# The four parts of the feed-forward: one behind another in the program instead of a loop on the engines

## The chip, the core and the metric

The kernel runs on one NeuronCore of a Trainium2 chip. The metric is the device time of one execution in microseconds (us); of several runs the median counts. The core has a matrix engine (PE, TensorE), three engines for element-wise work (DVE or VectorE, ACT or ScalarE, POOL or GpSimd), an engine that here issues the DMAs and clears semaphores (SP, SyncE), and 16 DMA engines. Each engine runs its own stream of instructions, and the streams meet only at semaphores and barriers. PE's clock has two levels in this trace, 2.4 GHz (granted clock 1.00) and 1.2 GHz (0.50).

## What is computed

The reference is a two-layer first block (layer norms, four kinds of attention, a gated projection), followed by a second block (dilated attention, an RWKV mixer, and a feed-forward). The change touches only the feed-forward at the very end:

```python
        h = rms_norm(x, norm_ffn_pre[l]) * (1.0 + sc2) + sh2
        f = jnp.square(jax.nn.relu(h @ w_ff1[l])) @ w_ff2[l]
        x = (x + gt2 * rms_norm(f, norm_ffn_post[l])).astype(x.dtype)
```

There are 1024 tokens, D = 1024, and the hidden layer has 4096 columns. Everything is float32.

## The kernel before

A float32 product is made of three products of halves: each operand is rounded to a high part, and the rest is its low part (`split_gemm`, whose matmul is line 208, in the order high times high, high times low, low times high). One step of a product is therefore three matmuls of 128x128 by 128x512.

The kernel is a row of stages. A stage is a `Stage` object with its own semaphores and one `nc.Block()`, in which each engine has its function. Each block ends with a barrier of all five engines: every engine drains (DRAIN), POOL gathers the arrivals and releases all (EVENT_SEMAPHORE). In the trace these carry the line of the `with nc.Block()` statement's code: L3992 for the stage ahead of the feed-forward (`mix_out`), L4153 for a part of the feed-forward, L75 for the block in `loop_edge`. PE's own sequencer rows are listed under PEld. Semaphores are cleared by SP. In a straight line of stages this is done at the start of the next stage's block (`clear_previous`, L70); at the edge of an engine loop it can't be, since the same semaphores are used by the next pass, so `loop_edge` (from L73) adds a block in which SP clears them (L66 and L135) while the others wait, and a second barrier (L75).

The feed-forward cuts the hidden layer in four parts of 1024 columns (`PARTS = 4`). `ffn_part` writes one part: 16 groups of 24 matmuls for the upward product (a group is one tile of 128 hidden columns and one half of the tokens), ReLU on ACT (L4281), square and split on DVE and ACT (L4225, L4277, L4220), then 32 groups of 12 matmuls for the downward product, whose sums are added to `f` by DVE (L4237 copies in the first part, L4239 adds in the others). That is 384 + 384 = 768 matmuls of a part. In the first part 42 of them are done ahead, in `mix_out`. PE's groups of the downward product use all eight PSUM banks, and the last DVE step of a part reads the bank that PE's last matmul filled.

The weights of a part are eight chunks of 1 MB, `ffn_weights_value`, in two buffers. SP issues the load of a chunk when PE has used the chunk two before it (`chunk_used`). POOL rounds each (L3959) and makes the low part (L3961). The loads of the next part's chunks 0 and 1 stand at the end of a part: chunk 0 behind PE's group 24 of the downward product, chunk 1 behind its last, group 32, that is when PE is done with the part.

The program before holds the first part, a loop body (`nc.Fori`, L4306) that runs twice, and the last part. So a part is left three times for the next, at three edges: from the first part into the loop, from the loop's end back to its start, and out of the loop. At each edge there are two barriers with the clears between them, and a register step and a branch at the last two (L4306).

Of the kernel before, what the change touches and what calls it, by code (L numbers as in the profile page):

```python
# [72 lines left out]
def loop_edge(k, weights=()):  # L73

    with k.nc.Block() as block:  # L75
        @block.sync
        def _(sp):
            if k.stages:
                k.stages[-1].clear_now(sp)
            for w in weights:  # L80
                w.clear(sp)
    while k.stages:
        k.stages.pop(0).scope.close()
# [2108 lines left out]
def second_block(k, a, out):  # L2192
    nc = k.nc
    w_in = a["w_in_2"][0].rearrange("(kt p) c -> p kt c", p=P)
    with ExitStack() as own:
# [11 lines left out]
        with ExitStack() as merged_scope:  # L2207
            oat_at = k.next_place()
            oat = k.sb("attention_out_channel_major", [P, 2, S], ctx=merged_scope)
            with ExitStack() as att_scope:  # L2210
                windows(k, a, w_in, mod, oat, att_scope)
            ort_at = k.next_place()
            k.x_two = k.sb("x_residual_two", [P, NT, D], ctx=merged_scope)
            assert ort_at == k.early.h_high_at
            wr_at = k.next_place()
            assert wr_at == k.early.pair_weights_at
            k.sb("pair_weights_place", [P, 2, 2, KT, P], ctx=merged_scope)
            merged_at = k.next_place()
            gates = Gates(k, w_in, oat_at, wr_at, merged_at)
            with ExitStack() as rwkv_scope:  # L2220
                rwkv(k, a, w_in, vec, oat, gates, rwkv_scope)
            assert merged_at == k.next_place()
            merged = k.sb("merged_channel_major", [P, KT, S], ctx=merged_scope)
            w_out = a["w_out_2"][0].rearrange("(kt p) c -> p kt c", p=P)
            branches(k, a, post, post_at, oat, merged, gates, w_out)
            ffn = FeedForward(k, a, oat_at, ort_at, wr_at, merged_at)
            mix_out(k, ffn, merged, gates, mod, post[:, 0, :])
            feed_forward(k, ffn, post[:, 1, :], out)
# [1892 lines left out]
def feed_forward(k, ffn, post, out):  # L4121


    nc = k.nc
    PARTS = 4
    f, x = k.x_two, ffn.x
    h_high, h_low, hid_high, hid_value, hid_low = ffn.h_high, ffn.h_low, ffn.hid_high, ffn.hid_value, ffn.hid_low
    w_high, loaded, weights, back = ffn.w_high, ffn.loaded, ffn.weights, ffn.back

    def ffn_part(part, which):  # L4130
        first, last = which == "first", which == "last"
        st = Stage(k, f"ffn_{which}_part")
        names = ("weights_rounded", "weights_split", "up_done", "down_done", "moved", "squared", "rounded",
                 "hidden_split", "added")
        wrounded, wsplit, up_done, down_done, moved, squared, rounded, split, added = (st.sem(n) for n in names)
# [6 lines left out]
        def chunk_used(eng, c):  # L4142

            if c < 4:
                eng.wait_ge(up_done, 4 * (c + 1))
            else:
                eng.wait_ge(down_done, NT * (c - 3))
# [5 lines left out]
        with nc.Block() as block:  # L4153
            @block.sync
            def _(sp):
                if first:
                    st.clear_previous(sp)
                    for s in ffn.sems_before:
                        sp.sem_clear(s)
                for c in range(2, 8):  # L4160
                    chunk_used(sp, c - 2)
                    ffn.load(sp, part, c)
                    if last and c == 5:

                        sp.dma_start(x[:], k.x_home).then_inc(back, 16)
                if not last:
                    chunk_used(sp, 6)
                    ffn.load(sp, part + 1, 0)
                    chunk_used(sp, 7)

                    sp.sem_clear(loaded[1])
                    ffn.load(sp, part + 1, 1)
                else:
                    tokens = out[0].rearrange("(t p) d -> p t d", p=P)
                    for t in range(NT):
                        sp.wait_ge(x_ready, t + 1)
                        sp.dma_start(tokens[:, t, :], x[:, t, :]).then_inc(x_away, 16)
                    sp.wait_ge(x_away, 16 * NT)

            @block.gpsimd  # L4180
            def _(pool):
                for c in range(1, 8 if last else 9):
                    pool.wait_ge(loaded[c % 8], 16)
                    if c >= 2:
                        chunk_used(pool, c - 2)
                    ffn.split_chunk(pool, c, wrounded, wsplit, c)
# [87 lines left out]
            def _(act):  # L4274
# [10 lines left out]
                if last:  # L4285
# [7 lines left out]
                    def root(t):  # L4293
                        act.wait_ge(out_mean, t + 1)
                        nc.scalar.activation(rms[:, t, 0:1], rms[:, t, 0:1], ACT.Sqrt).then_inc(out_root, 1)  # L4295
# [3 lines left out]
                    for t in range(NT):  # L4299
                        square(1, t)  # L4300
                        root(t)
        if not last:
            loop_edge(k, [SemaphoreGroup(loaded[:1] + loaded[2:] + (ffn.away if first else []))])

    ffn_part(0, "first")
    with nc.Fori(1, PARTS - 1) as part:  # L4306
        ffn_part(part, "middle")
    ffn_part(PARTS - 1, "last")


# [28 lines left out]
```

## Time and profile before

| | |
|---|---|
| median of 3 runs | 3971.34 us (3970.75 to 3974.9) |
| profiled execution, its own time | 3972.07 us |
| its span | 3970.3 us |
| PE busy | 3698.7 us, 93% of the span |
| DVE, ACT, POOL busy | 1727.8, 1153.5, 711.9 us |
| mean granted clock of PE | 0.970 |

The span is from the first instruction to the last in the profiled execution; 1.8 us of its time lie outside. The views that are used are the page (busy time of each engine), the timeline (instructions in order of time), the waits, the stretches (busy time and granted clock in a window), the lines' own instructions, and the DMA view.

### The profile page before, as it was taken

The page shows a single profiled execution, that of the slowest core. Times are in us where ns is not written, and L with a number is a line of the kernel's source. Part 1 is how long each engine was busy: PE and PEld are TensorE (multiplying, and loading weights), DVE is VectorE, ACT ScalarE, POOL GpSimd, SP SyncE. Part 2 cuts the span into 40 slices and gives each one's busy share as a digit, 9 for nine tenths or more (in the row PEclk, how much of TensorE's full clock was granted, in tenths as well). Part 3 has the DMA queues.
Part 4 walks back from the last instruction along what each step waited for, and adds up shares of the span by engine and source line. Part 5 has one row for each costly group of instructions (what it writes and reads, how often), then busy time and mean ns, then how long its engine had stood idle before and what let it go on. Part 6 is the DMA issues. An engine that isn't in the chain of part 4 may idle for free. (4 is left out here: it accounts for less than half of the span.)

```text
span 3970.3 us, 67451 instructions
## 1 busy us (share of the span) xinstructions
PE 3698.7 (93%) x29462; PEld 2799.6 (71%) x29462; DVE 1727.8 (44%) x3002; ACT 1153.5 (29%) x2208; POOL 711.9 (18%) x248
## 2 busy tenths in 40 slices
PE   6899998998999999899889999998999999999998
PEld 5664667886655678779667777776687468787876
DVE  6645546446455454521764545544003252323133
ACT  2436333014363331201644444343110121101011
POOL 2110004121100031221011111110322022323221
PEclk9999899999998999999899999999999999999999
DMA  4121101211211012212110000000222211111112
GB/s 153 53 87 44 60 16 60 87 64 65 75 58 46 22 53 97 108 43 75 51 35 24 25 25 31 25 24 18 82 69 77 85 43 53 43 47 49 42 54 106
DMA packets 190181, 225.67 MB, mean 57 GB/s; under 512 B 20990, under 2 KB 168000, under 8 KB 187080
## 3 DMA queue, kind: packets, MB, share of 16 engines
q1 hardware_dynamic: 189896, 221.47, 16.9%
q8 instruction: 227, 3.72, 0.4%
q14 instruction: 58, 0.48, 0.0%
HBM read 188.89 MB, written 32.56 MB: 56 GB/s over the span
## 5 line engine op out<-in xcount | busy, mean ns | idle before, releaser
L193 POOL CAST weights_high<-weights_value 128x2048 fp32r<-128x2048 f32 x34 | 66.7, 1962 | 1258.9 <-DMA weights_value<-in_w_in_dram 999.1
L208 PE MATMUL banks<-h_high,weights_high 128*128 128x512 f32 x608 | 242.5, 399 | 8.1 <-PEq L830 5.1
L208 PE MATMUL banks<-h_high,weights_low 128*128 128x512 f32 x608 | 239.8, 394 | 0.0
L208 PE MATMUL banks<-ffn_in_high,ffn_weights_high 128*128 128x512 f32 x512 | 205.0, 400 | 7.8 <-PEq L75 7.5
L208 PE MATMUL banks<-ffn_in_low,ffn_weights_high 128*128 128x512 f32 x512 | 204.0, 398 | 0.0
L208 PE MATMUL banks<-ffn_in_high,ffn_weights_low 128*128 128x512 f32 x512 | 203.6, 398 | 0.0
L4281 ACT ACTIVATE hidden_value<-banks 128x512 f32<-128x512 f32 x64 | 38.3, 599 | 556.7 <-PE banks L208 556.6
L208 PE MATMUL banks<-ffn_weights_high,hidden_high 128*128 128x512 f32 x512 | 199.2, 389 | 0.0
L208 PE MATMUL banks<-ffn_weights_low,hidden_high 128*128 128x512 f32 x512 | 199.2, 389 | 0.0
L208 PE MATMUL banks<-ffn_weights_high,hidden_low 128*128 128x512 f32 x512 | 199.2, 389 | 0.0
L208 PE MATMUL banks<-h_high_again,pair_weights_high 128*128 128x512 f32 x384 | 179.4, 467 | 7.1 <-PEq L2318 7.1
L3959 POOL CAST ffn_weights_high<-ffn_weights_value 128x2048 fp32r<-128x2048 f32 x32 | 60.7, 1895 | 632.4 <-DMA ffn_weights_value<-in_w_ff_dram 418.7
L195 POOL TENSOR_TENSOR weights_low<-weights_value,weights_high 128x2048 fp32r<-128x2048 f32 x34 | 161.2, 4741 | 2.7
L4225 DVE TENSOR_TENSOR hidden_value<-hidden_value 128x512 f32<-128x512 f32 x64 | 65.1, 1018 | 215.1 <-ACT hidden_value L4281 215.1
L208 PE MATMUL banks<-weights_high,mixed_high 128*128 128x256 f32 x512 | 148.7, 290 | 8.4 <-PEq L2038 8.4
L208 PE MATMUL banks<-h_split_low,pair_weights_high 128*128 128x512 f32 x384 | 152.5, 397 | 0.0
L850 PE MATMUL banks<-keys,queries 64*128 64x512 f32 (+3 forms) x512 | 107.5, 535 | 48.3 <-ACT attention_scratch L968 42.8
L3961 POOL TENSOR_TENSOR ffn_weights_low<-ffn_weights_value,ffn_weights_high 128x2048 fp32r<-128x2048 f32 x32 | 151.7, 4740 | 2.6
L208 PE MATMUL banks<-h_high_again,pair_weights_low 128*128 128x512 f32 x384 | 150.3, 391 | 0.0
L208 PE MATMUL banks<-weights_high,h_high 128*128 128x256 f32 (+1 forms) x512 | 145.6, 284 | 1.9 <-PEq L625 1.9
L208 PE MATMUL banks<-weights_low,mixed_high 128*128 128x256 f32 x512 | 146.9, 287 | 0.0
L208 PE MATMUL banks<-weights_high,second_low 128*128 128x256 f32 (+1 forms) x512 | 145.7, 284 | 0.0
(481 smaller groups left out, 9158.3 us busy)
## 6 DMA issues: line engine op xcount, KB each, us to landing
ffn_weights_value<-in_w_ff_dram SPq DMA_DIRECT2D x32, 1024.0 KB, 5.4
weights_value<-in_w_in_dram SPq DMA_DIRECT2D x24, 1024.0 KB, 5.3
attention_scratch<-in_ada_w_dram SPq DMA_DIRECT2D x12, 1024.0 KB, 5.3
pair_weights_value<-in_w_in_dram SPq DMA_DIRECT2D x24, 512.0 KB, 3.9
ndow_weights_value<-in_w_in_dram SPq DMA_DIRECT2D x10, 1024.0 KB, 5.2
weights_value<-in_w_out_dram SPq DMA_DIRECT2D x8, 1024.0 KB, 5.4
gates_value<-in_w_in_dram SPq DMA_DIRECT2D x16, 512.0 KB, 4.8
first_mixed<-in_ada_w_dram SPq DMA_DIRECT2D x6, 1024.0 KB, 5.2
```

The costliest lines, as they stand in the source:

```text
L193: nc.gpsimd.tensor_copy(high, value).then_inc(rounded, 1)
L195: nc.gpsimd.tensor_tensor(low, value, high, ALU.subtract).then_inc(done, 1)
L208: mm = nc.tensor.matmul(out, x, y, start=(first and i == 0 and j == 0), stop=(last and i == n - 1 and j == 2))
L850: mm = nc.tensor.matmul(slot(e, at + done, size), q(p, e, t), key(p, e, done * P, (done + size) * P), start=True, stop=turned_part is None)
L3959: nc.gpsimd.tensor_copy(high[:], value[:]).then_inc(rounded, 1)
L3961: nc.gpsimd.tensor_tensor(low[:], value[:], high[:], ALU.subtract).then_inc(split, 1)
L4225: nc.vector.tensor_tensor(place(hid_value, g), place(hid_value, g), place(hid_value, g), ALU.mult).then_inc(squared, 1)
L4281: nc.scalar.activation(place(hid_value, g), k.bank(g % 4), ACT.Relu).then_inc(moved, 1)
```

## The change

`ffn_part` is called four times from the program, so that the four parts stand one behind another. The block with the second barrier, its clears and the loop's register steps are gone. Each part has semaphores under its own name, and SP clears those of the part before at the start of each part (`clear_previous`, as between other stages). The semaphores that tell of landed weights are no longer cleared between parts, they count on: part number `part` waits for `16 * (part + 1)`. The loop's loads took their place in memory from a register; now it is a constant.

```diff
-        st = Stage(k, f"ffn_{which}_part")
+        st = Stage(k, f"ffn_part_{part}")
...
             def _(sp):
+                st.clear_previous(sp)
                 if first:
-                    st.clear_previous(sp)
                     for s in ffn.sems_before:
                         sp.sem_clear(s)
...
                     chunk_used(sp, 7)
-
-                    sp.sem_clear(loaded[1])
                     ffn.load(sp, part + 1, 1)
...
                 for c in range(1, 8 if last else 9):
-                    pool.wait_ge(loaded[c % 8], 16)
+                    pool.wait_ge(loaded[c % 8], 16 * (part + 1))
...
-        if not last:
-            loop_edge(k, [SemaphoreGroup(loaded[:1] + loaded[2:] + (ffn.away if first else []))])
 
     ffn_part(0, "first")
-    with nc.Fori(1, PARTS - 1) as part:
+    for part in range(1, PARTS - 1):
         ffn_part(part, "middle")
     ffn_part(PARTS - 1, "last")
```

What this does to SP's program at the edge from the first part into the second, before the change (`ISA` rows of L4171, L66, L135 and L70 are semaphore clears, the branches of L4153 and L76 leave and enter a block, and `ffn_weights_value` are the two buffers of loaded weights):

```order
L3942 DMA ffn_weights_value_30583<-in_w_ff_2_dram 128x8x256
L4171 ISA
L3942 DMA ffn_weights_value_30584<-in_w_ff_2_dram 128x8x256
L4153 UNCONDITIONAL_BRANCH
L76 UNCONDITIONAL_BRANCH
L66 ISA x9
L135 ISA x9
L75 UNCONDITIONAL_BRANCH
L4306 UNCONDITIONAL_BRANCH
L4154 UNCONDITIONAL_BRANCH
L3942 ISA
L3942 DMA ffn_weights_value_30583<-in_w_ff_2_dram 128x8x256
```

And at the same place after it:

```order
L3942 DMA ffn_weights_value_30583<-in_w_ff_2_dram 128x8x256
L3942 DMA ffn_weights_value_30584<-in_w_ff_2_dram 128x8x256
L4153 UNCONDITIONAL_BRANCH
L4154 UNCONDITIONAL_BRANCH
L70 ISA x9
L3942 DMA ffn_weights_value_30583<-in_w_ff_2_dram 128x8x256
```

The clear of L4171 ahead of the last load is gone, the 18 clears between two barriers are gone, and 9 clears stand now behind the one barrier, ahead of the load of the part's chunk 2.

PE's program where the loop's body ended and the last part began, before (-) and now (+), or unmarked where both have it (the matmuls are the last of a downward product and the first of an upward one):

```order
 L208 MATMUL banks<-ffn_weights_high_30582,hidden_low 128x512
 L4153 UNCONDITIONAL_BRANCH
-L4306 REGISTER_ALU
-L4306 COMPARE_AND_BRANCH
-L4188 UNCONDITIONAL_BRANCH
+L4186 UNCONDITIONAL_BRANCH
 L208 MATMUL banks<-ffn_in_high,ffn_weights_high_30581 128x512
 L208 MATMUL banks<-ffn_in_low,ffn_weights_high_30581 128x512
```

The register step and the conditional branch are gone, and the matmuls on both sides are the same. Behind the last part of before, PE's program is longer by one part (12848 rows against 12081), since the loop's body stands there twice.

## Rows read from the trace of the kernel before

**Rows 1.** The page, section 1: busy us (share of the span) xinstructions
```profile
PE 3698.7 (93%) x29462; PEld 2799.6 (71%) x29462; DVE 1727.8 (44%) x3002; ACT 1153.5 (29%) x2208; POOL 711.9 (18%) x248
```

**Rows 2.** Stretches, PE, first three parts: window, length, busy (instructions), clock, DMA share, GB/s
```profile
3243.87:3410.97 167.10, 167.10 (x726) 1.00 0.14 45
3413.42:3591.87 178.45, 178.45 (x768) 0.99 0.15 47
3594.47:3772.89 178.42, 178.42 (x768) 0.99 0.14 46
```

**Rows 3.** PE's waits in the feed-forward: engine, line, waited for; total us, times, longest
```profile
PE banks L208 <- PEq L75: 7.5, 3, 2.6
```

**Rows 4.** Timeline at the edges: start, us, instruction, count, [idle before, releaser]
```profile
3410.59 0.39 PE L208 MATMUL banks<-ffn_weights_high,hidden_low 128*128 128x512 f32 x1
3411.01 0.69 DVE L4237 COPY x_residual_two<-banks 128x512 f32<-128x512 f32 x1 [2.03 <-PE banks L208]
3411.07 0.37 SPq L3942 DMA_DIRECT2D ffn_weights_value<-in_w_ff_dram  x1
3413.42 0.75 PE L208 MATMUL banks<-ffn_in_high,ffn_weights_high 128*128 128x512 f32 x1 [2.44 <-PEq L75]
...
3594.47 0.80 PE L208 MATMUL banks<-ffn_in_high,ffn_weights_high 128*128 128x512 f32 x1 [2.59 <-PEq L75]
...
3775.32 0.78 PE L208 MATMUL banks<-ffn_in_high,ffn_weights_high 128*128 128x512 f32 x1 [2.43 <-PEq L75]
```

**Rows 5.** Lines L4153, L66, L135, L75 at the first edge: count, ns min/median/max, first to last start
```profile
L4153 DVEq DRAIN  x1: 725/725/725, 3411.0 to 3411.0; - x1
...
L4153 PEldq EVENT_SEMAPHORE  x1: 51/51/51, 3411.9 to 3411.9; - x1
...
L66 SPq EVENT_SEMAPHORE_RANGE_CLEAR  x9: 25/25/30, 3412.0 to 3412.4; - x9
...
L135 SPq EVENT_SEMAPHORE_RANGE_CLEAR  x9: 25/30/30, 3412.5 to 3412.9; - x9
...
L75 PEldq EVENT_SEMAPHORE  x1: 51/51/51, 3413.2 to 3413.2; - x1
```

**Rows 6.** Edge with one barrier, `mix_out` to first part: PE's release (L3992), its next matmul
```profile
L3992 PEldq EVENT_SEMAPHORE  x1: 51/51/51, 3243.8 to 3243.8; - x1
...
3243.87 0.47 PE L208 MATMUL banks<-ffn_in_high,ffn_weights_high 128*128 128x512 f32 x1 [0.30 <-PEq L3992]
```

**Rows 7.** Line L4306, PE's sequencer: the loop's branch
```profile
L4306 PEldq COMPARE_BRANCH  x2: 76/154/232, 3594.2 to 3775.2; - x2
```

**Rows 8.** Stretches, PE: the first matmuls of each part
```profile
3413.42:3416.91 3.49, 3.49 (x8) 0.51 0.70 241
3416.91:3420.40 3.49, 3.49 (x16) 1.00 0.00 0
3594.47:3597.92 3.45, 3.45 (x8) 0.52 0.70 238
3775.32:3778.79 3.47, 3.47 (x8) 0.52 0.75 254
```

**Rows 9.** Two shorter waits of PE elsewhere: timeline, and the stretches behind them
```profile
31.08 0.39 PE L208 MATMUL banks<-h_high,weights_forget_high 128*32 128x512 f32 x1 [1.78 <-DVE second_low L1488]
...
875.50 0.39 PE L208 MATMUL banks<-h_high,weights_forget_high 128*32 128x512 f32 x1 [1.81 <-DVE first_low L1488]
...
31.00:34.00 3.00, 2.92 (x13) 1.00 1.11 388
...
874.00:878.00 4.00, 2.50 (x11) 1.00 0.00 0
```

**Rows 10.** Timeline, POOL: low part of the second part's chunk 1
```profile
3418.54 4.62 POOL L3961 TENSOR_TENSOR ffn_weights_low<-ffn_weights_value,ffn_weights_high 128x2048 fp32r<-128x2048 f32 x1
```

**Rows 11.** DMA queues: the page; part one; the loop's second pass (its only queue)
```profile
q8 instruction: 227, 3.72, 0.4%
...
q8 instruction: 6, 0.10, 0.2%
...
q1 hardware_dynamic: 6041, 8.15, 13.8%
```

## The prediction

> **What bounds the kernel now.** I began with the page: PE is busy for 3698.7 us of the span, 93% [rows 1], so the first question is whether PE ever stands in the part that the change touches. The stretches of the feed-forward say no inside a part: in each of the first three parts PE is busy for the whole of its window, 167.10 us with 726 matmuls, 178.45 and 178.42 us with 768 [rows 2]. The reader is to see that busy equals length there. So nothing that the change does to SP, POOL or DVE inside a part can speed it up, and only what keeps PE from working at the edges can be won. PE's waits say that this is one kind of wait, L75, three times, 7.5 us in all [rows 3]. L75 is the second barrier, the one in the loop's edge.
>
> The timeline at the edges gives each: PE is idle for 2.44, 2.59 and 2.43 us [rows 4]. The instructions of the barrier lines take the first one apart [rows 5]. PE's last matmul runs from 3410.59 to 3410.98. DVE copies its bank from 3411.01 to 3411.70 [rows 4], and its drain of 0.725 us ends at about 3411.75. PE leaves the first barrier at 3411.9. Then SP clears 18 semaphores, from 3412.0 to 3412.9 and a little, and PE leaves the second barrier at 3413.2 [rows 5]; its matmul starts at 3413.42. So about 0.9 us of the wait belong to the last copy and the first barrier, 1.3 us to clears and second barrier, and 0.2 us to what follows.
>
> There is a second loss behind the wait. The first eight matmuls of the second part take 3.49 us at a granted clock of 0.51 (1.2 GHz for nearly all of it), and the next sixteen take as long at 1.00 (2.4 GHz) [rows 8]. Both other edges look the same, eight in 3.45 and 3.47 us [rows 8]. PE stood for 2.4 to 2.6 us ahead of each. This is also why the windows of 178.4 us have a mean clock of 0.99 [rows 2].
>
> **The change, part by part.**
>
> *Second barrier, clears, loop steps (removed).* What is left between the parts is the first barrier. DVE's last copy has to be done before it, and it isn't touched. For what follows one barrier, the nearest row is the edge from `mix_out` to the first part, which is of the new kind: PE leaves the barrier at 3243.8 and its matmul starts at 3243.87 [rows 6]. I take 0.1 us. At the first edge PE then starts at 3411.9 + 0.1 = 3412.0 (3412.02 with what the rounding hides), which is 1.05 us behind the end of its last matmul instead of 2.44. The other edges have the same chain: DVE's last step (here an add of 0.69 us) and one barrier, so I take 1.05 there too. The gain in idle time is 1.39 + 1.54 + 1.38 = 4.3 us. The second edge gives more since the branch back takes PE 232 ns, against 76 ns where the loop is left [rows 7].
> The bounds of the remaining wait: not under the 0.30 us of the edge where no engine was late [rows 6], and not over what it is now, 2.44. I take 1.05, since DVE's copy is as long as it was.
>
> *The clock.* In the first part, which had no such fall, a matmul takes 167.10 / 726 = 0.230 us [rows 2], so eight take 1.84 us. Now they take 3.49, 3.45 and 3.47 us [rows 8]. The loss is 1.65 + 1.61 + 1.63 = 4.9 us. It goes if a wait of 1.05 us does not bring the clock down. Waits of 1.78 and 1.81 us ahead of dense matmuls left it at 1.00 in the stretches behind them [rows 9]; waits of 2.43 to 2.59 us brought it down three times in three [rows 4, 8]. At 1.05 us, on the near side of both kept ones, I count the whole 4.9 us as won; the other end is none of it.
>
> *Nine clears at the start of each part (moved).* They stood in the edge; they now stand on SP ahead of its load of chunk 2. Nine take 0.5 us (the first nine of the edge start from 3412.0 to 3412.4 [rows 5]). That load waits for PE to have used chunk 0 anyway, four groups of 24 matmuls or 96 x 0.230 = 22.1 us into the part. Cost: nothing; without this cover 0.5 us.
>
> *The load of the next chunk 1.* It is issued when PE is done with the part, at 3411.07 [rows 4], and its low part is done at 3418.54 + 4.62 = 3423.2 [rows 10]. PE needs it at its fifth group. Now that is 3412.0 + 22.1 = 3434.1, some 3 us earlier in relation to the load than before. 11 us are left. So this is what is late next, and it isn't late. The load starts a little earlier, since the clear of L4171 and, in the loop, the register steps for its address are gone; this earns nothing, as DVE's drain, not SP, comes last at the barrier.
>
> *Fetching the code.* The loop's body stands in the program twice, so its second copy has to be fetched. In the part that runs straight (the first) the instruction queue moved 6 packets, while in the loop's second pass no instruction packet is seen at all, the data queue is the only one [rows 11]. So six fetches are new. From the page, 227 packets took 0.4% of 16 engines' span [rows 11], 0.004 x 16 x 3970 / 227 = about 1.1 us of one DMA engine each. Their cost to PE is nothing by the first part, where PE was busy for all of 167.10 us while it fetched as many [rows 2, 11]. The other end is that PE stands for each; see the rivals.
> The Trainium skill (Runtime: NRT & Kernel Launch, section on instruction fetch mechanics) says that the instruction memory is a queue filled in order, with nothing kept that would serve a loop, so by that rule the loop's second pass fetches what straight code does and the new fetches are none. The row differs, no packet in that pass. The sum is the same by both, 0.
>
> The same section says that a taken branch to a target outside the window held forces a fetch and a stall, which is why full unrolling is preferred. What this trace shows is 232 against 76 ns, so 0.16 us at one edge; by the rule a whole fetch would be won there.
>
> *Sum.* 4.3 + 4.9 = 9.2 us. The profiled execution has 3972.07 us, a span of 3970.3 and 1.8 us around it, which nothing here touches: it would become 3962.9. The profiled one lies 0.7 us over the median of the runs; against the median the forecast is 3971.34 - 9.2 = 3962.1 us, 0.23% less.
>
> **The rivals.**
>
> *A, the clock falls all the same.* The waits stay at 1.05 us, and the clock falls behind one, two or all three. Each costs 1.6 us: 3963.7, 3965.4, or with all three 3967.0, a gain of 4.3 us. For it: the trace has no wait of about 1 us between two dense stretches of such matmuls to compare with, and 2.43 us was enough each time. Against it: the two waits of 1.8 us.
>
> *B, fetches stall PE (slower).* The instruction packets for the second copy come late, with PE waiting at each. Place: the third part, six times. If each wait is 1.1 us, the length of a fetch, this is 6.7 us, and 3968.8 comes out. It turns to slower when a stall costs over 9.2 / 6 = 1.5 us; a stall of 2.4 us would also bring the clock down, 2.4 + 1.6 = 4.0 us each, 24 us in all, 3986, and slower than before by 15. Against it: no idle time in the first part with as many fetches, which is why I give it little.
>
> *C, another wait takes the place of the second barrier.* POOL, SP or ACT would come to the barrier late, or PE would wait for what the clears had covered. Then 3971.3 stays. In the trace SP's load is issued by 3411.44 and ACT has nothing to do there, while DVE's drain ends last; little speaks for it. That the second barrier is still there is excluded by the program: PE's rows have nothing between L4153 and its matmul but the branch into the block.
>
> **How the numbers follow.** About 0.2% (7.9 us, so 3963.4) is what a measurement of this kernel can tell from no change. The forecast gets 0.81, rival A 0.11 (all of it within 0.2%), B 0.04 (three quarters of it slower, the rest within), C 0.04 (within). The forecast itself lies only 1.3 us beyond that line. The runs of before lie from 0.6 us below their median to 3.6 above, so I put 0.17 of its 0.81 within 0.2% and 0.64 faster. This gives faster 0.64, same 0.17 + 0.11 + 0.01 + 0.04 = 0.33, slower 0.03. The range: the low end is a wait of 0.6 instead of 1.05 us at each edge (1.4 us) and 0.6 us of scatter, 3960.2; the high end is rival A with all three falls, 3967.0. Left out are B, C and a run far off, together under 0.2.
>
> **What would show it.** PE's waits in the feed-forward: three for L4153 instead of L75, each near 1.05 us, none of another kind; over 1.3 us would show a step missed in the barrier. The first eight matmuls of each part in 1.84 us at a clock of 1.00; at 0.5 it is A. The second and third part busy for all of their window, now 176.8 us for 768 matmuls (178.45 - 1.62); idle time inside the third, with q8 packets beside it, is B. The DMA view of the third part with six instruction packets. The forecast is wrong if the span falls by under 8 or over 10.5 us.

## The result, and the profile after

| | before | after |
|---|---|---|
| median, with the first runs | 3970.75 us (7 runs, 3966.51 to 3974.9) | 3960.03 us (7 runs, 3954.54 to 3964.72) |
| all runs of this study, but the single one beside `e5` to `e8` | 3970.56 us (68 runs, 3962.92 to 3978.69) | 3961.59 us (25 runs, 3951.02 to 3967.13) |
| span of the first profiled execution | 3970.3 us | 3957.7 us |

The ratio of the first runs is 0.9973, with a 95% interval from 0.9963 to 0.9983. So the changed kernel is faster by 0.27%, and the forecast was 0.23%. (The ratios, here and below, are not the quotients of the medians beside them; they differ from these by up to 0.0005.) The measured 3960.03 us lie 0.2 us below the low end of the range, 3960.2: the range was missed, narrowly. The 12.6 us between the two spans are neither number, and the experiments had to say why.

First the waits of PE in the feed-forward (engine, line, waited for; total us, times, longest), the answer to [rows 3]:

```profile
PE banks L208 <- PEq L4153: 3.1, 3, 1.1
PE banks L208 <- PEq L3992: 0.3, 1, 0.3
```

L75 with 7.5 us is gone. L4153, the barrier at the end of a part, stands in its place with 3.1 us. The timeline at the three edges (start, us, instruction, count, [idle before and its releaser]) answers [rows 4]:

```profile
3406.99 0.39 PE L208 MATMUL banks<-ffn_weights_high,hidden_low 128*128 128x512 f32 x1
3407.41 0.37 SPq L3942 DMA_DIRECT2D ffn_weights_value<-in_w_ff_dram  x1
3407.42 0.69 DVE L4235 COPY x_residual_two<-banks 128x512 f32<-128x512 f32 x1 [2.03 <-PE banks L208]
3408.43 0.47 PE L208 MATMUL banks<-ffn_in_high,ffn_weights_high 128*128 128x512 f32 x1 [1.05 <-PEq L4153]
...
3586.38 0.47 PE L208 MATMUL banks<-ffn_in_high,ffn_weights_high 128*128 128x512 f32 x1 [1.04 <-PEq L4153]
...
3764.33 0.47 PE L208 MATMUL banks<-ffn_in_high,ffn_weights_high 128*128 128x512 f32 x1 [1.05 <-PEq L4153]
```

The reader is to see 1.05, 1.04, 1.05 instead of 2.44, 2.59, 2.43, and 0.47 us for the first matmul instead of 0.75: the clock is up. DVE's copy is as long as before. The barrier's own rows at the first edge (line, sequencer, count, ns min/median/max, first to last start) are the answer to [rows 5]:

```profile
L4153 DVEq DRAIN  x1: 725/725/725, 3407.4 to 3407.4; - x1
...
L4153 PEldq EVENT_SEMAPHORE  x1: 51/51/51, 3408.3 to 3408.3; - x1
```

PE leaves the barrier at 3408.3 and its matmul starts at 3408.43. The stretches of PE (window, length, busy (matmuls), clock, DMA share, GB/s) answer [rows 2] and [rows 8]: the first eight matmuls of the second part, then that part and the two others.

```profile
3408.43:3410.37 1.94, 1.94 (x8) 1.00 0.86 225
...
3408.43:3585.33 176.90, 176.90 (x768) 1.00 0.15 48
3586.38:3763.28 176.90, 176.90 (x768) 1.00 0.15 48
3764.33:3941.23 176.90, 176.90 (x768) 1.00 0.21 75
```

Eight in 1.94 us at 1.00 instead of 3.49 at 0.51, and a part in 176.90 us instead of 178.45. The third part, whose code has to be fetched now, is busy for all of its window as well. Its DMA queues (packets, MB, share), the answer to [rows 11]:

```profile
q1 hardware_dynamic: 6270, 8.39, 14.7%
q8 instruction: 6, 0.10, 0.2%
```

Six instruction packets are there, and PE did not stand for one of them.

So much for the edges. What the feed-forward gained is best read from its first matmul to the end of the span, before and after (the same columns, each from its own trace):

```profile
3243.87:3970.30 726.43, 702.42 (x3030) 0.98 0.17 55
```

```profile
3240.27:3957.70 717.43, 697.82 (x3030) 0.99 0.17 56
```

This is 9.0 us less: 4.6 us of busy time (the clock) and 4.4 us of idle time. The remaining 3.6 us of the spans' 12.6 lie ahead of 3240.27, where nothing was changed.

### The profile page after: what moved, and what is told of

Read it like the earlier page. It is cut to its first block and busy times, and to the rows that moved or that the text cites. A ratio compares the mean times of both kernels' runs of the same rounds, so it can differ in the third digit from the quotient of the medians.

```text
span 3957.7 us, 67331 instructions
## 1 busy us (share of the span) xinstructions
PE 3693.3 (93%) x29462; PEld 2793.7 (71%) x29462; DVE 1733.6 (44%) x3002; ACT 1154.9 (29%) x2208; POOL 710.9 (18%) x248
```

## The experiments

Theory S says that all beyond the 9 us at the edges is scatter of the part ahead of the feed-forward; its rival T, that the whole program became faster. Theory E says that the barrier with its clears made the gain and the loop did not. Theory C is on the clock: it falls behind long waits and not behind those of 1 us.

### The two kernels again

`e1_before_again` is the kernel before, unchanged, timed against itself.

> The kernel before, unchanged, timed against itself, to see the scatter that an unchanged kernel has. Theory S (the 1.5 us by which the result went beyond the forecast of 9.2 us is scatter of the runs, not work at the edges): the ratio's interval contains 1, single runs spread over some 8 us (7 runs of before: 3966.5 to 3974.9), and the profile's time up to the feed-forward's first matmul (3243.87 us in the first trace) differs by up to 3 us from it, while from there to the end it has 726.4 us, to 0.5 us. Rival T (the changed program is faster ahead of the feed-forward too, where its trace is 3.6 us shorter): this trace reaches the feed-forward within 1 us of 3243.87, and single runs stay within 3 us.

Measured: 3972.0 us (11 runs, 3965.45 to 3978.69) against 3970.08 (29 runs, 3962.92 to 3977.53), ratio 1.0001 [0.9992, 1.0010]. `e2_after_again` and `e9_after_more` are the changed kernel, unchanged.

> The changed kernel again. Theory S: 9.0 us faster than before at the feed-forward (the trace gives 717.4 us from the feed-forward's first matmul to the end instead of 726.4), so a ratio near 0.9977 when more runs are taken; the first matmul of the feed-forward lies anywhere within 3 us of the trace before. Rival T: the first matmul of the feed-forward is again at 3240.3 us, to 1 us, 3.6 us ahead of before, and the ratio is near 0.9968.

> The changed kernel for the third time, to pool its runs with those of before. Theory S (the work at the edges gives 8.9 us, all beyond it is scatter ahead of the feed-forward): from the feed-forward's first matmul to the end 717.5 us, to 0.2 us, as in its two traces; the pooled median lies 8 to 10 us under before. Rival T (the whole program is faster by 10.7 us or more): the pooled difference stays at 10.7 us or over.

Measured: 3961.59 us (7 runs), ratio 0.9974 [0.9962, 0.9985], and 3962.53 us (11 runs) against 3970.72 (21 runs), ratio 0.9979 [0.9970, 0.9988]. The stretch from the feed-forward's first matmul to the end, in `e1_before_again`, `e2_after_again` and `e9_after_more`:

```profile
3245.35:3971.64 726.29, 702.29 (x3030) 0.98 0.17 55
```

```profile
3243.45:3960.94 717.49, 697.82 (x3030) 0.99 0.16 56
```

```profile
3247.87:3965.33 717.46, 697.80 (x3030) 0.99 0.17 56
```

The times from the feed-forward's first matmul on repeat to 0.2 us: 726.4 and 726.3 against 717.4, 717.5 and 717.5. The time at which its first matmul starts does not repeat. In the twelve traces of this study, whose programs are alike up to there, it lies between 3237.04 and 3247.87 us. The third trace of the changed kernel is the latest of all, so the 3.6 us of the first one were luck. Theory S holds and rival T falls. The scatter is larger than was expected: the starts lie up to 6.8 us from the 3243.87 of the first trace, where 3 us were expected, and the 11 runs of `e1` spread over 13 us, where 8 were. The pooled medians differ by 9.0 us (3970.56 and 3961.59, 0.23%); that this agrees with the traces to a tenth is luck too, the means of the same runs differ by 9.7 us.

What scatters can be seen in part. `e6` (below) has the earliest first matmul of all, 3237.04, and `e7`, on the same chip, a late one, 3245.58. Between the same two matmuls ahead, number 2000 and number 4000, they took (the same columns):

```profile
399.34:756.19 356.85, 324.76 (x2002) 0.97 0.17 57
```

```profile
396.69:759.73 363.04, 332.83 (x2003) 0.94 0.17 56
```

In the slower one PE was granted less clock, and 6.2 of the 8.5 us arose there. But the clock is not the whole of it: of the 3.6 us between the first traces of the two kernels, PE's busy time ahead of the feed-forward makes only 0.8 (2996.3 and 2995.5 us), and its idle time the other 2.8 (247.6 and 244.8 us). Where that idle time arose stays open.

### Straight parts, but with the two barriers

`e3_straight_two_barriers` is the kernel before with one edit in the loop (and a name):

```diff
-        st = Stage(k, f"ffn_{which}_part")
+        st = Stage(k, f"ffn_part_{part}")
...
-    with nc.Fori(1, PARTS - 1) as part:
+    for part in range(1, PARTS - 1):
```

> The parts stand one behind another as in the changed kernel, but each edge keeps its second block with the 16 to 18 clears and the second barrier. It undoes the barrier part of the change and keeps the straight code. Theory E (all of the gain comes from the second barrier with its clears, the loop itself costs next to nothing): PE stands 2.3 to 2.45 us at each edge, the first eight matmuls of each part take 3.4 to 3.5 us at half clock, and the time is within 1 us of before; against before only the branch back is saved, 0.2 to 0.5 us. Rival L (the loop, its branch and its register steps, made the wait): PE stands about 1.1 us and most of the 9 us is won.

Measured: 3968.67 us (11 runs, 3965.86 to 3978.42), ratio 1.0001 [0.9992, 1.0010]. PE's first matmuls of the parts two to four, and the stretches of 3.50 us behind them:

```profile
3413.32 0.70 PE L208 MATMUL banks<-ffn_in_high,ffn_weights_high 128*128 128x512 f32 x1 [2.31 <-PEq L75]
...
3594.38 0.77 PE L208 MATMUL banks<-ffn_in_high,ffn_weights_high 128*128 128x512 f32 x1 [2.62 <-PEq L75]
...
3774.98 0.58 PE L208 MATMUL banks<-ffn_in_high,ffn_weights_high 128*128 128x512 f32 x1 [2.19 <-PEq L75]
...
3413.32:3416.82 3.50, 3.50 (x9) 0.51 0.68 238
3594.38:3597.88 3.50, 3.50 (x9) 0.53 0.58 205
3774.98:3778.48 3.50, 3.50 (x9) 0.53 0.73 255
```

The medians differ by 1.4 us, where 1 was expected, but the interval of the ratio has room for both. The waits are 7.1 us in all, against 7.5 with the loop, and the clock fell behind each. From the feed-forward's first matmul to the end it takes 726.07 us, 0.4 us less than the first trace of before and 0.2 less than the second. So writing the loop out straight saved 0.2 to 0.4 us of the 9.0, and the second barrier with its clears, and the clock behind it, cost the other 8.6. Theory E holds, and rival L, by which the waits would fall to 1.1 us, does not. Two waits lie outside the 2.3 to 2.45 us that were expected: 2.19 us at the third edge, and 2.62 us at the second, longer than in the loop. SP's clears show why the second is so long:

```profile
L66 SPq EVENT_SEMAPHORE_RANGE_CLEAR  x9: 25/30/31, 3592.8 to 3593.3; - x9
...
L135 SPq EVENT_SEMAPHORE_RANGE_CLEAR  x7: 25/30/31, 3593.7 to 3594.0; - x7
```

Nine clears go from 3592.8 to 3593.3, and the next begins at 3593.7, where one every 0.06 us was the rule. SP stood for some 0.3 us between two clears. Without this stop, as an estimate, the straight parts would have saved 0.5 to 0.7 us instead of 0.2 to 0.4. `e8`, below, has 15 clears at its second and third edge, and waits of 2.60 and 2.13 us there; one gap of 0.37 us lies between its clears at the second edge (3592.24 to 3592.61), so it is the same kind at the same edge. No instruction packet moved in either gap; the next one is seen 2.5 us behind it in both traces. Whether SP waited for code is therefore not shown, and the cause of the stop stays open. In the changed kernel no clears stand between PE and its work, and nothing waits for SP there.

### A chosen wait at each edge

Four kernels are the changed one with a second, nearly empty block between the parts. For the first:

```diff
+    idle = k.sem("ffn_idle")
+
+    def pause(clears):
+        with nc.Block() as block:
+            @block.sync
+            def _(sp):
+                for _ in range(clears):
+                    sp.sem_clear(idle)
+
     ffn_part(0, "first")
-    for part in range(1, PARTS - 1):
-        ffn_part(part, "middle")
+    pause(0)
+    ffn_part(1, "middle")
+    pause(6)
+    ffn_part(2, "middle")
+    pause(12)
     ffn_part(PARTS - 1, "last")
```

> The changed kernel with a second block between the parts, in which SP clears one unused semaphore 0, 6 and 12 times at the three edges. It doubles the barrier alone and then adds a chosen wait. A clear takes about 0.056 us (18 of them from 3412.0 to 3413.0 in the trace before) and a second barrier alone 0.35 us, so PE should stand 1.4, 1.7 and 2.1 us. Theory C (the clock falls only behind waits longer than those of 1.8 us that left it alone elsewhere): the first two edges keep the clock at 1.00, eight matmuls in 1.84 us; the third is between what the traces know. Rival A (any wait of over 1 us can bring the clock down, and the changed kernel was lucky in where its waits lay): one of the first two edges shows eight matmuls in 3.4 us.

> The same with 12, 0 and 6 clears, so that each length of wait lies at another place: PE should stand 2.1, 1.4 and 1.7 us. Theory C: the edges of 1.4 and 1.7 us keep the clock; that of 2.1 us as in the run before. Rival A: the fall goes with the place and not with the length, so another edge falls than by theory C.

> The same with 6, 12 and 9 clears: 1.7, 2.1 and 1.9 us. Theory C: 1.7 us keeps the clock. 1.9 and 2.1 us tell where between 1.8 us (kept) and 2.4 us (fell) it turns, or whether it falls only sometimes there.

> The same with 9, 15 and 15 clears: 1.9, 2.3 and 2.3 us. Theory C: the two of 2.3 us fall as in the kernel before, eight matmuls in 3.4 to 3.5 us and so 1.6 us lost at each; 1.9 us as in the run before this one. Rival A: no difference between 1.9 and 2.3 us.

Their single times, 3963.26, 3959.74, 3967.16 and 3968.99 us (and 3963.98 us for the kernel before beside them), say little beside the scatter; the edges say it. In each, the stretches of 3.50 us behind the three waits (the same columns) hold 15 matmuls at full clock, and fewer where it fell. First `e5`, then `e6`, `e7` and `e8`:

```profile
3409.09:3412.59 3.50, 3.50 (x15) 1.00 0.83 268
3587.61:3591.11 3.50, 3.50 (x15) 1.00 0.80 270
3766.46:3769.96 3.50, 3.50 (x11) 0.70 0.77 261
```

```profile
3406.11:3409.61 3.50, 3.50 (x9) 0.57 0.76 262
3585.94:3589.44 3.50, 3.50 (x15) 1.00 0.90 284
3764.45:3767.95 3.50, 3.50 (x15) 1.00 0.85 272
```

```profile
3414.30:3417.80 3.50, 3.50 (x15) 1.00 0.85 272
3593.22:3596.72 3.50, 3.50 (x15) 1.00 0.76 261
3771.90:3775.40 3.50, 3.50 (x15) 1.00 0.78 264
```

```profile
3413.66:3417.16 3.50, 3.50 (x15) 1.00 0.81 266
3593.16:3596.66 3.50, 3.50 (x11) 0.70 0.60 210
3773.73:3777.23 3.50, 3.50 (x15) 1.00 0.72 252
```

The waits ahead of them, from the timelines, with the clears at that edge:

| kernel | edge 1 | edge 2 | edge 3 |
|---|---|---|---|
| `e5` | 0: 1.38 us, kept | 6: 1.61, kept | 12: 1.96, fell |
| `e6` | 12: 1.96, fell | 0: 1.38, kept | 6: 1.61, kept |
| `e7` | 6: 1.62, kept | 12: 2.01, kept | 9: 1.78, kept |
| `e8` | 9: 1.79, kept | 15: 2.60, fell | 15: 2.13, kept |

All seven waits from 1.38 to 1.79 us kept the clock, at all three edges, as did the nine waits of 1.05 us in the three traces of the changed kernel. Two of 1.96 us lost it, while 2.01 and 2.13 us kept it. The 2.60 us lost it, as did the 2.19 us and more of `e3` and of the kernel before. So at these edges theory C holds for short waits. Around 2 us length does not decide, and neither does the edge: the third edge lost the clock behind 1.96 us in `e5` and kept it behind 2.13 us in `e8`. Each kernel was profiled once, so an edge could also fall in one execution and not in the next. The expectation that both long waits of `e8` fall was a miss.

Theory C does not hold everywhere. Ahead, in the attention stages, PE waits 0.68 and shortly behind it 0.94 us, and dense matmuls follow. The two traces of the kernel before, first the one that the prediction was read from, then `e1`:

```profile
374.39 0.44 PE L666 MATMUL banks<-attention_scratch,values 128*64 128x128 f32 x4 [0.68 <-DVE first_mixed L751]
375.78 0.55 PE L208 MATMUL banks<-weights_high,h_high 128*128 128x256 f32 x1 [0.94 <-PEq L625]
...
375.78:378.98 3.20, 3.20 (x15) 0.50 0.20 45
```

```profile
374.57 0.35 PE L208 MATMUL banks<-weights_high,h_high 128*128 128x256 f32 x1 [0.94 <-PEq L625]
...
374.57:377.77 3.20, 3.20 (x27) 1.00 0.20 46
```

The same code behind the same wait of 0.94 us lost the clock in one execution and kept it in the other; of the twelve traces, five have the fall there. So the nine waits of 1.05 us at the edges kept the clock, but being short does not by itself keep it. What decides a fall in one execution and not in the next was not tried.

A fall costs the same each time. The 3.50 us of the stretches above end before some of the falls do, for in `e5` and `e8` the clock fell only 1.4 us behind PE's start (in `e5` it is 1.00 from 3766.46 to 3767.86 and 0.50 from 3767.88 on). Over 7.00 us each has 24 matmuls instead of 30; the falls of `e5`, `e6` and `e8`, then the first edge of before and that of the changed kernel:

```profile
3766.46:3773.46 7.00, 7.00 (x24) 0.76 0.39 131
...
3406.11:3413.11 7.00, 7.00 (x24) 0.76 0.38 131
...
3593.16:3600.16 7.00, 7.00 (x24) 0.76 0.30 105
...
3413.42:3420.42 7.00, 7.00 (x24) 0.76 0.35 120
...
3408.43:3415.43 7.00, 7.00 (x30) 1.00 0.49 150
```

From its first matmul to the end of its last, a part of 768 matmuls with a fall took 178.4 to 178.5 us in all of these kernels, and one without took 176.9, so a fall costs 1.5 us.

An empty block costs 1.38 - 1.05 = 0.33 us, the price of a barrier by itself. Six clears added 0.23 us to PE's wait and twelve 0.58 to 0.63, that is 0.04 to 0.05 us each, less than the 0.056 of the expectations, which put these waits 0.1 to 0.2 us too long.

### No barrier between the parts

`e4_one_block` (and `e10_one_block_more`, the same kernel again) puts all four parts in one block. The five functions of a part are returned and called part after part, and the nine semaphores count on. What PE has to wait for now that no barrier does it:

```diff
+        def wait_ge(self, sem, n):
+            each = [c for s, c in zip(shared, counts) if s is sem]
+            self.engine.wait_ge(sem, n + (each[0] * self.part if each else 0))
...
+                if part:
+                    pe.wait_ge(wsplit, 0)
                 for g in range(2 * KT):
...
+                    if part and g < 4:
+                        pe.wait_ge(added, NT + g + 1 - 2 * NT)
                     if g >= 4:
...
+                if part:
+                    pe.wait_ge(added, 0)
                 for n in range(2):
```

> The changed kernel without any barrier between the parts: the four parts are in one block, and the nine semaphores of a part count on through all four; PE waits for DVE's release of a bank before it refills it, and for the low part of chunk 0. It goes on where the change stopped. Theory E: PE's idle time at the edges falls from 3 x 1.05 us to nothing or some 0.1 us, so 3.1 us faster than the changed kernel (about 714.3 us from the feed-forward's first matmul to the end), and 12.1 us faster than before, ratio 0.9970. Rival W (another wait stands right behind the barrier, for DVE's bank or POOL's low part): part of the 1.05 us stays, as a wait for DVE or POOL.

> The version without barriers between the parts, again. From the feed-forward's first matmul to the end 713.7 us, 3.8 us less than the changed kernel, as in its first trace. If whole runs follow, their pooled median lies 3 to 5 us under that of the changed kernel. The scatter ahead of the feed-forward (ten traces reach it between 3237.0 and 3245.6 us with the same code) is as large as this, so single comparisons of whole runs may not show it.

Measured: 3959.41 us (11 runs), ratio 0.9973 [0.9964, 0.9982], and 3957.83 us (11 runs), ratio 0.9973 [0.9964, 0.9982]. The timeline at the first edge of `e4_one_block`:

```profile
3410.86 0.39 PE L208 MATMUL banks<-ffn_weights_high,hidden_low 128*128 128x512 f32 x1
3411.09 0.40 PE L208 MATMUL banks<-ffn_in_high,ffn_weights_high 128*128 128x512 f32 x1
3411.28 0.37 SPq L3942 DMA_DIRECT2D ffn_weights_value<-in_w_ff_dram  x1
3411.29 0.69 DVE L4251 COPY x_residual_two<-banks 128x512 f32<-128x512 f32 x1 [2.03 <-PE banks L208]
```

PE goes from one part to the next in the step of its matmuls, 0.23 us, and DVE's last copy lies beside its work. From the feed-forward's first matmul to the end:

```profile
3244.15:3957.85 713.70, 697.14 (x3030) 0.99 0.17 56
```

This is 3.7 us less than in the changed kernel; the second trace has 713.72. The expectation said 3.1, from three idle times of 1.05. Idle time fell by these 3.1 us, and busy time by 0.7, which the expectation left out: a wait costs the step from the last matmul's start to the next one's (3408.43 - 3406.99 = 1.44 us instead of 0.23), and from the first matmul behind it to the ninth 1.94 us pass instead of 1.87. Three times 1.21 + 0.07 is 3.8. Rival W falls, there is no wait for DVE or POOL. Over 22 runs the median is 3958.62 us, 3.0 under that of the changed kernel's 25, which by itself lies within what these runs scatter; it is the traces that show the difference.

## Why the forecast was right and wrong

**The bound, right.** The gain came from the edges. PE is busy in all of every part's window before and after. `e3`, which undoes only the barrier part of the change, brings the waits and the falls of the clock back.

**The wait that is left, right.** 1.05 us at each edge was worked out from DVE's copy, the first barrier and the 0.1 us of the edge from `mix_out`. The traces have 1.05, 1.04, 1.05. The term of 4.3 us measured 4.4.

**The clock, right in kind and slightly over.** It stayed up three times in three. The term was 4.9 us and measured 4.6. The eight matmuls at full clock were priced at 8 x 0.230 = 1.84 us, while the first eight behind a wait take 1.94 us, the first of them being longer (0.47 us instead of 0.40). That the row of 1.8 us could be carried to 1.05 us at these edges is confirmed by the seven waits in between. But the ground was thinner than it seemed: the same trace has the fall behind 0.94 us that is shown above, in a stage with shorter matmuls ahead of the wait, and the prediction did not weigh it.

**The moved clears, the load of chunk 1 and the fetches, right at nothing.** The row on the loop's second pass, no instruction packets, and the six of the changed kernel's third part are as said, and PE was busy through them. In place of the 0.16 us for the loop's branch `e3` measured 0.2 to 0.4 us for the loop as a whole, or an estimated 0.5 to 0.7 without SP's stop. The branch back took 232 ns, with no instruction packet in the pass behind it, so this loop had little to win from unrolling by itself. The Trainium skill (Runtime: NRT & Kernel Launch, section on instruction fetch mechanics) has a taken branch to a target outside the window held pay for a fetch. The trace shows a longer branch where it was taken (232 against 76 ns), but no such fetch.

**The range, wrong.** The step that failed is "0.6 us of scatter" at the low end. It was read from how far the lowest of three runs lay below their median. The runs of one kernel reach over 16 us (68 of before, 3962.9 to 3978.7), and the medians of 7, 7 and 11 runs of the changed kernel were 3960.03, 3961.59 and 3962.53. So a median of 7 lay 1.6 us off the pooled one for no reason of the change. The 2.1 us between the forecast and the result are made up of this 1.6, of 0.8 by which the median of three runs of before (3971.34) lies over that of 68, and of 0.2 the other way, by which the sum of 9.2 us lies over the 9.0 of the traces. With 2 us each way for the scatter of the medians, the range would have begun at about 3959. The same error stands in the criterion "wrong if the span falls by under 8 or over 10.5 us": one span fell by 12.6 and another, `e9_after_more`, by only 5.0, with the same work won.

**The rivals.** A did not happen at 1.05 us at these edges, but is real from 1.96 us on there, and behind 0.94 us in the attention stage in five traces of twelve. B did not happen. C did not happen; what took the place of the second barrier is the first, at the price that was forecast.

## What to carry to other kernels

A barrier between stages costs what the slowest engine's last step and the barrier take, and, once PE has stood for some 2 us, often 1.5 us of clock behind it: here half of the gain was clock. A short wait can cost as much, as behind 0.94 us in the attention stage, with another wait of 0.68 us close ahead of it. Count the waits of PE at the edge of a loop and take out what others do there between two barriers: here that was nearly all of the gain, and the loop itself almost none. Take the scatter of a median from many runs or leave room for it, and read a small gain from the stretch that was changed, where it repeats to 0.2 us while the whole scatters by over 10.

## What the runs showed of the hardware

- A barrier of all five engines with nothing in between costs PE 0.33 us (1.38 against 1.05 us), and a semaphore clear on SP about 0.06 us from start to start.
- At the edges between the parts the clock was kept behind all 16 waits of 1.05 to 1.79 us, lost behind 1.96 us twice, kept behind 2.01 and 2.13 us, and lost behind all ten from 2.19 to 2.62 us. The loss was 1.5 us each, and the fall came up to 1.4 us behind PE's start.
- Behind waits of 0.68 and 0.94 us, 1.4 us apart, the same code lost the clock in five of twelve traces.
- The second pass of the loop's body, 768 matmuls with their weight loads, moved no instruction packets, and the same code written a second time moved 6 of 16 KB. Neither made PE wait.
- SP's straight row of clears stopped for 0.3 us at the second edge of `e3`, and PE, which waited for the barrier behind it, stood that much longer. A stop of the same length lies at the second edge of `e8`.
- Twelve executions of the same code reached the same matmul between 3237.0 and 3247.9 us.
